# Low weights ahead of the convolution, and down-projections that wait for their inputs piece by piece

### What is the reference?

```python
# first block: the up-projection has a causal convolution of 3 taps behind it
up = causal_dwconv(jnp.einsum("bld,df->blf", h, ffn_up[l]), ffn_conv_w[l])
act, val = jnp.split(up, 2, axis=-1)
x = x + jnp.einsum("blf,fd->bld", jax.nn.silu(act) * val, ffn_down[l])

# second block: the same without the convolution
x = x + g2 * swiglu(modulate(rmsnorm_2(x, norm2_g), sh2, sc2), ffn_w1, ffn_w3, ffn_w2)
```

### What was edited?

In `ffn_up_dve`, `split_lo` of piece k + 3 is no longer behind the body of k but inside it: for k = 0 and 4 it stands alone as before, for k = 1 and 5 behind the sum of the bank (and so where it was), for k = 2 and 6 ahead of the first convolution, for k = 3 and 7 between the sum and the second convolution, ahead of the product and of `f_lo`. In the second block there is no convolution, so that only the split of k = 3 and 7 moves: ahead of the product. In `project_down` the six pieces of the first output now each wait for the tiles of `ff` that they read, in place of one wait for all 44. `hidden` is the count of tiles made before this phase; the second block's later outputs keep their plain loop.

```diff
-        def project_down(pe, phase, first=0, last=4, under=None):
+        def project_down(pe, phase, first=0, last=4, under=None, hidden=None):
             with pe.Fori(first, last) as i:
                 for q in range(24):
                     if under is not None and q == 4:
                         under()
+                    if hidden is not None and q < 6:
+                        pe.wait_ge(ff_lo, hidden + min(8 * q + 8, KF))
...
@@ ffn_up_dve, body(i, rnd, k)
+                if k % 4 == 0:
+                    split_lo(dve, rnd, k + LOOK)
                 if k % 4 == 1:
                     dve.wait_ge(used, rnd * 8 + k + 1)
                     if f == 0:
...
                         dve.sem_inc(ff_conv, 1)
+                    split_lo(dve, rnd, k + LOOK)
+                if k % 4 == 2:
+                    split_lo(dve, rnd, k + LOOK)
                 if k % 4 == 2 and f == 0:
                     dve.wait_ge(*freed(phase, i, 4, o - 1))
...
                     sum_halves(dve, total, o).then_inc(free[o], 1)
+                    split_lo(dve, rnd, k + LOOK)
                     dve.wait_ge(*freed(phase, i, 4, o))
                     if f == 0:
                         conv(dve, conv_v[:], total, w, 3, i * 8 + (CONV0 + 2 * o)).then_inc(conv_v_done, 1)
...
             if f == 0:
-                round_dve(dve, phase, 22, body)
+                with dve.Fori(0, 22) as i:
+                    for k in range(8):
+                        body(i, i + ROUND0[phase], k)
             else:
...
                         body(r, rnd, k)
-                        split_lo(dve, rnd, k + LOOK)
                         if s < 160 and s % 5 in (1, 3):
@@ TensorE, second block, then first block
-            pe.wait_ge(ff_lo, 2 * KF)
-            project_down(pe, "ffn_down2")
+            project_down(pe, "ffn_down2", 0, 1, hidden=KF)
+            project_down(pe, "ffn_down2", 1)
...
-            pe.wait_ge(ff_lo, KF)
...
-            project_down(pe, "ffn_down", 0, 1)
+            project_down(pe, "ffn_down", 0, 1, hidden=0)
```

### Where does the old version spend its time?

The page is one execution under the profiler, slowest core; times in us unless marked ns, Lnnn a source line. Parts: engine busy times, 40 slices in busy tenths (PEclk is TensorE's granted clock), DMA queues, the critical chain, the costliest instruction groups (busy, mean ns, idle before and its releaser), DMA issues. The chain is left out here.

```text
span 3631.2 us, 74071 instructions
## 1 busy us (share of the span) xinstructions
PE 3400.4 (94%) x28442; PEld 2925.7 (81%) x28442; DVE 2487.3 (68%) x4288; ACT 1680.9 (46%) x2556; POOL 247.3 (7%) x415
## 2 busy tenths in 40 slices
PE   9999998989899999999899986888888899999998
PEld 8998887878788888888788975776667788888887
DVE  5759995556778887677754864766665777776455
ACT  5547773324455555444212344434443455555343
POOL 0000000000000000011111212211110000000000
PEclk9999998989999999999999998989998999999999
DMA  5546662234455455676444720000003466665553
GB/s 196 182 146 246 256 254 79 71 118 171 151 185 182 178 183 177 243 246 241 168 173 177 256 93 12 8 6 7 8 6 117 161 231 226 225 227 197 176 187 137
DMA packets 94344, 572.22 MB, mean 158 GB/s; under 512 B 12657, under 2 KB 14961, under 8 KB 37521
## 3 DMA queue, kind: packets, MB, share of 16 engines
q1 hardware_dynamic: 72000, 493.49, 38.3%
q0 software_dynamic: 22096, 75.32, 6.2%
HBM read 566.66 MB, written 2.10 MB: 157 GB/s over the span
## 5 line engine op out<-in xcount | busy, mean ns | idle before, releaser
L253 DVE TENSOR_TENSOR w_lo<-raw,w_hi 128x1024 fp32r<-128x1024 f32 x880 | 1041.7, 1199 | 212.1 <-ACT w_hi L246 200.8
L246 ACT ACTIVATE w_hi<-raw 128x1024 fp32r<-128x1024 f32 (+1 forms) x877 | 894.7, 1038 | 607.3 <-PE po L288 314.0
L287 PE MATMUL po<-hh,w_hi 128*128 128x512 f32 x2816 | 991.0, 397 | 24.3 <-DVE hh L394 10.0
L288 PE MATMUL po<-hh,w_lo 128*128 128x256 f32 x2816 | 784.7, 279 | 0.0
L287 PEld LDWEIGHTS po<-hh,w_hi 128*128 128x128 f32 x2816 | 529.2, 188 | 162.3 <-DVE w_lo L253 19.6
L288 PEld LDWEIGHTS po<-hh,w_lo 128*128 128x128 f32 x2816 | 531.2, 189 | 0.0
L287 PE MATMUL po<-ff,w_hi 128*128 128x512 f32 x1408 | 496.4, 397 | 10.8 <-DVE ff L1831 7.5
L288 PE MATMUL po<-ff,w_lo 128*128 128x256 f32 x1408 | 395.4, 281 | 0.0
L287 PEld LDWEIGHTS po<-ff,w_hi 128*128 128x128 f32 x1408 | 266.9, 190 | 72.8 <-issue 8.1
L288 PEld LDWEIGHTS po<-ff,w_lo 128*128 128x128 f32 x1408 | 268.5, 191 | 0.0
L267 PE MATMUL po<-hh,w_lo 128*128 128x256 f32 x928 | 266.3, 287 | 1.3 <-DVE w_lo L253 1.2
(11 more groups left out here) (575 smaller groups left out, 6386.7 us busy)
## 6 DMA issues: line engine op xcount, KB each, us to landing
raw<-ffn_up SPq DMA_DIRECT2D x176, 1024.0 KB, 4.9
raw<-w_in SPq DMA_DIRECT2D x112, 1024.0 KB, 4.9
late_w<-ada_late POOLq DMA_DIRECT2D x256, 256.0 KB, 4.3
raw<-ffn_down SPq DMA_DIRECT2D x64, 1024.0 KB, 5.0
raw<-ada SPq DMA_DIRECT2D x32, 1024.0 KB, 6.9
raw<-w_out SPq DMA_DIRECT2D x32, 1024.0 KB, 4.8
raw<-ffn_down SPq DMA_DIRECT2D x32, 768.0 KB, 4.3
raw<-glu SPq DMA_DIRECT2D x16, 1024.0 KB, 4.9
```

The costliest lines, as they stand in the source:

```text
L246: act.activation(w_hi[:, k % 4, 0:width], raw[:, k // 2 % ring, (k % 2) * PW:(k % 2) * PW + width], ACT.Copy).then_inc(hi_ready, 1)
L253: dve.tensor_tensor(w_lo[:, k % 4, 0:width], raw[:, k // 2 % ring, (k % 2) * PW:(k % 2) * PW + width], w_hi[:, k % 4, 0:width].bitcast(F32 ...
L287: pe.matmul(halves(bank), hi, pair[:, :, t, :], start=first and n == 0, stop=False)
L288: mm = pe.matmul(po[bank][:, 0:T], lo, pair[:, 0, t, :], start=False, stop=last and n == len(tiles) - 1)
```

### How fast was the old version?

| what | value |
|---|---|
| time, median of 3 runs | 3627.08 us |
| the three runs | 3634.30, 3623.11, 3627.08 us |
| span of the profiled execution (its own time is not listed apart from the three) | 3631.2 us |
| PE (TensorE matmul) busy | 3400.4 us, 94% |
| DVE (VectorE) busy | 2487.3 us, 68% |
| ACT (ScalarE) busy | 1680.9 us, 46% |
| first up-projection from its 13th tile to its end, 971 to 1478 us: PE, DVE, ACT busy | 501.2, 404.1, 262.3 of 507 us |
| second up-projection, 2880 to 3366 us: PE, DVE, ACT busy | 486.0, 341.4, 267.3 of 486 us |

### What was expected?

The prediction took VectorE's own chain to bound the first up-projection and TensorE the second. Its terms were 3627 + 79 for the first up-projection's waits - 8 for the stops = 3698 us, range 3655 to 3720.

### Did it help?

Run time went up by 1.8%.

| what | before | after |
|---|---|---|
| time, median of 4 runs (before: the three above and one more) | 3630.69 us | 3695.05 us |
| ratio of the times, 95% interval | | 1.0177, 1.0156 to 1.0199 |
| span of the profiled execution | 3631.2 us | 3694.0 us |
| first up-projection, first product to first product of its down-projection | 965.4 to 1482.7: 517.3 us | 960.1 to 1545.4: 585.3 us |
| second up-projection, start of the last product ahead of it to start of its own last | 2858.5 to 3365.8: 507.3 us | 2920.4 to 3434.5: 514.1 us |

The kernel became slower by 64 us. The stages of the two traces say where: +68.0 us in the first up-projection and its transition, +6.8 in the second, -5.9 in the stretch after it. The parts that the change doesn't touch were together 6.1 us shorter, 5.4 of it ahead of the first up-projection; with them the sum is the 62.8 us by which the two spans differ.

A forecast was written before the change was run, and what follows sets the result against it.

The forecast's parts named there:

- VectorE's chain sets the pace: First up-projection: VectorE's own instruction chain, not TensorE, sets the round of 23.16 us, with hardly an idle gap.
- The wait ahead of the second convolution: First up-projection: the moved split waits there for ScalarE's w_hi, 2.05 us with a table load, 0.8 us without.
- The wait behind the round's last tile: First up-projection: VectorE's wait there grows from 0.61 to about 1.8 us, the split covering ScalarE's work being gone.
- The sum per round: First up-projection: waits add 4.0 us a round, +3.6 after slack; over 22 rounds +79 us.
- the 0.4 of slack: First up-projection: perhaps 0.4 us a round of the added 4.0 us is taken by slack.
- The stops ahead of the down-projections: Finer waits remove 7.5 us of stops, with about 4 us of half-clock work; late VectorE partly eats the first: -8 us.
- The second up-projection: Second block, no convolution on VectorE: TensorE sets the pace and the reorder costs nothing.
- The strongest way to faster: TensorE's three pieces of lead absorb VectorE's waits; stops and some first-stage lag go: 3612 us; faster had chance 0.14.

### Why was the prediction right?

The main cause of the slowdown is that VectorE, whose chain paces the first up-projection, now stands waiting for rounded weights (w_hi) that ScalarE makes later in its own order. VectorE's waits for w_hi in that stage went from 14.1 to 98.3 us, its round from 23.16 to 26.68 us, and the stage from 517.3 to 585.3 us. With the same VectorE order and only ScalarE's rounding of two pieces a round moved ahead of the SiLU, the stage took 525.5 us and the kernel 3632.48, level with the kernel before (ratio 1.0004, 0.9983 to 1.0025). With VectorE's old order and the finer waits of the down-projections kept, the stage took 512.6 us and the kernel 3622.65. So the order costs 73 us in this stage, and 60 of them are the wait for what ScalarE makes behind the SiLU, shown and not only argued. The other 13 us go with the waits behind the multiplied tiles, which stayed; no run removed those by themselves. Forecast were 3698 us, measured were 3695.05.

- **VectorE's chain sets the pace.** The prediction read this from a round of 23.16 us "with hardly an idle gap". The gaps were there: VectorE's timeline has 3.53 us of them in that round, most of them waits for ScalarE and TensorE. The pace was right all the same: after the change VectorE's 21 full rounds took 26.66 to 26.89 us, whether or not TensorE ran at half clock in them. (What the prediction calls the low weights of piece 7 are made behind the work on piece 7 and belong to the piece three ahead; and two of four splits move per pair of banks, not per bank.)
- **The wait ahead of the second convolution.** The prediction took it from the old trace: end of the first convolution to end of the next w_hi, 2.8 us, less a sum of 0.7, leaves 2.05 where ScalarE has a table load, and 0.8 where it has none (exactly, the old trace gives 2.77 - 0.69 = 2.08). By the same measure, from the convolution's end to the split's start less the sum, the trace after has 2.80 - 0.69 = 2.11 and 1.53 - 0.69 = 0.84. The profile shows 1.60 and 0.68 of it as waits for w_hi; in the first, 0.51 of the rest is the sum waiting for TensorE. With only that split moved and the other left in the SiLU's time, the wait was 1.06 and 0. With only the first split moved, no wait was added. Part of the loss is the pair's alone: a round grew by 3.5 us with both moved, by 1.4 with the second alone (24.52) and by 0.3 with the first alone (23.43). The split of piece 5 was what VectorE did while ScalarE worked on the SiLU. It went ahead of the convolution, and the next split, which needs ScalarE's result, moved up into the gap.
- **The wait behind the round's last tile.** Expected to grow from 0.61 to about 1.8; measured 1.75. The same wait where there is no table load, 0.33 us, was not in the sum.
- **The sum per round.** +3.6 forecast, 26.68 - 23.16 = +3.52 measured. VectorE's idle gaps in a round grew from 3.53 to 7.08 us: its waits for w_hi by 3.75 (4.36 - 0.61), against +4.0 in the prediction's sum, and the others fell by 0.20. So part of the 0.4 of slack was there, in VectorE's waits for TensorE above all (14.0 us in the stage before, 5.7 after). Smaller waits were taken up to a larger share: with two pieces rounded ahead of the SiLU they grew by 1.47 us a round and the round by 0.70, with the second split alone by 2.53 and 1.36; there VectorE's waits for TensorE fell to about 1 us in the stage. For 22 rounds +3.52 is 77 us. VectorE's last tile came 75.6 us later than with the old order and the finer waits (592.9 against 517.3 us behind the stage's first product), and TensorE, which runs ahead of it, began the down-projection 72.7 us later (585.3 - 512.6).
- **The stops ahead of the down-projections.** The prediction gave -8 us for 7.5 us of stops and about 4 us of half-clock work, less what a late VectorE eats. The finer waits alone gave 11 us (ratio 0.9963, 0.9941 to 0.9984). In their trace the first stage is 4.7 us shorter, which is the first stop. The stretch behind the second up-projection is 5.9 us shorter there as in the changed kernel; 2.8 of it are the second stop, and nearly all of the other 3.1 the nine tiles behind it that had started 0.64 us or more apart instead of 0.35. In the changed kernel the first stop's gain lies within the late first stage.
- **The second up-projection.** The prediction said that the reorder costs nothing there. That stage is 6.8 us longer in the trace of the changed kernel (514.1 against 507.3), but it is 514.1 us also with the old order and the new waits, so the order doesn't explain it. VectorE's waits for w_hi grew there too, from 9.9 to 40.8 us, and TensorE waited for low weights (w_lo) in neither trace: where TensorE sets the pace, they cost nothing. The 6.8 us are TensorE's pitch: 16 of the 22 rounds took 0.353 us a tile instead of 0.347. What selects it is open.
- **The strongest way to faster**, that three pieces of lead would absorb VectorE's waits, failed: lead absorbs a delay once, and this one comes back every round. TensorE's waits for w_lo went from 2.8 to 61.1 us.
- **How close it came.** Forecast was +71 us, measured +64. In the traces the pace of the first up-projection gave +72.7 (+79 forecast), the two stops -10.6 (-8), the second up-projection +6.8 and all the rest -6.1 (both forecast as 0). That the last two cancel, and that the median of the kernel before moved from 3627.08 to 3630.69 us with a fourth run, is luck; the main term came from the mechanism and was 8% too large.

What the forecast leaned on, that an engine doesn't take a later instruction past a waiting one, is also stated in the Trainium skill, "TensorE: Matmul & The Clock Gate" (Architectural detail: the array is 16× 32×32, not 1× 128×128), which calls ScalarE and VectorE strict first-in, first-out queues. The trace agrees: VectorE's split stood 1.60 us while convolution work behind it was ready (the sum that it reads had ended at 1241.47), and ScalarE made the w_hi behind the SiLU although it could be made earlier, as the run that rounds it ahead of the SiLU shows.

The two gaps ahead of the second convolution's split, 2.11 and 0.84 us, differ by 1.27 us, and the table load that only the first has takes 1.28 us (it starts at 1240.38). The Trainium skill, "ScalarE activation tables: per-element evaluation and per-set limits" (What a function is on this engine), gives 1283 ns between functions of two sets; the trace agrees.

### What carries over to other kernels?

When two in-order engines feed each other, the place of an instruction is worth what it covers: before moving work earlier "to have it ready", look at which wait of the other engine it filled, and at whether the instruction that moves up into its place already has its input at that time. If the consumer's order is to change, change the producer's order with it: with two pieces a round rounded earlier on ScalarE, the stage went from 585.3 to 525.5 us, though not to the 512.6 of the old order. A wait costs only where its engine sets the pace: VectorE's waits for w_hi grew by 31 us in the second up-projection too, and no product of TensorE waited for them. One wait for all inputs ahead of a stage, where its first product needs only some of them, is worth splitting: it gave 11 us here (6 to 21) for two stops of 7.5 us together; behind the second stop the products had also run at half clock, worth about 3 us.

### What did the runs show of the hardware?

TensorE now stands still for 1.9 to 2.1 us once in nearly every round of the first up-projection. At ten of these 21 stops its products then ran at half clock for a time, and at the others they did not. One of the ten, in TensorE's timeline after the change:

```profile
1262.60 0.50 PE L287 MATMUL po<-hh,w_hi 128*128 128x512 f32 x1 [2.08 <-DVE w_lo L253]
1263.06 0.39 PE L287 MATMUL po<-hh,w_hi 128*128 128x512 f32 x1
1263.42 0.63 PE L287 MATMUL po<-hh,w_hi 128*128 128x512 f32 x1
1264.06 0.63 PE L287 MATMUL po<-hh,w_hi 128*128 128x512 f32 x1
```

From 1263.42 on the pitch is 0.64 us instead of about 0.35, until 1266.62. The granted clock of that stretch was 0.50 (1.2 of 2.4 GHz), the mean of the stage 0.97 (1.00 before). It cost the kernel little, because VectorE set the pace: its rounds with and without such a stretch took the same 26.66 to 26.68 us, but for the first.

The pitch of a weight tile's two products also differs at a granted clock of 1.00 with no wait recorded. Over most of the second up-projection it was 0.347 us before and 0.353 after:

```profile
3000.29 0.40 PE L287 MATMUL po<-hh,w_hi 128*128 128x512 f32 x1
3000.64 0.39 PE L287 MATMUL po<-hh,w_hi 128*128 128x512 f32 x1
3000.98 0.40 PE L287 MATMUL po<-hh,w_hi 128*128 128x512 f32 x1
```

```profile
3050.06 0.40 PE L287 MATMUL po<-hh,w_hi 128*128 128x512 f32 x1
3050.41 0.40 PE L287 MATMUL po<-hh,w_hi 128*128 128x512 f32 x1
3050.77 0.40 PE L287 MATMUL po<-hh,w_hi 128*128 128x512 f32 x1
```

The kernel runs that stage as five loops, of 6, 5, 5, 5 and 1 rounds, and the pitch keeps to one of the two values throughout a loop. Before, all five ran at 0.347 us; after, the first, second and fourth ran at 0.353. That is 16 rounds of 64 tiles at 0.0066 us more (0.3533 against 0.3467), 6.8 us, all that the stage lost. The run with the piecewise waits alone has the same three loops at 0.353; with only the second split moved two loops have it (10 rounds), and the stage took 511.8 us. So it does not follow VectorE's order; what selects it was not found.
